# A turned row in a logits bank, and the gate's product on GpSimd, in an attention stage

## The diff under test

The row of 1/sum of passes 0 to 12 goes to a bank of logits, the one that the first head of the pass after next uses (bank 0). Before it TensorE waits for VectorE's reading of the third head of the next pass, which used that bank last, and the first head of the pass after next waits for ScalarE's copy of the row. In passes 13 to 17 the row stays in the rotation of banks 4 and 5. The product with the gate moves, in all passes, from VectorE to GpSimd, ahead of the sums of squares.

```diff
+def row_in_logits(n):
+    return n < SMALL_PASS - 1
+
-TURN_BANK_USERS = [step for step in attention_order() if step[0] in ("turn", "row")]
+TURN_BANK_USERS = [(kind, n) for kind, n in attention_order() if kind == "turn" or (kind == "row" and not row_in_logits(n))]

 def turn_bank(kind, n):
+    if kind == "row" and row_in_logits(n):
+        return logits_bank(GROUP * (n + 2))
     return 4 + TURN_BANK_USERS.index((kind, n)) % 2
...
                 elif kind == "out":
                     t0, r = tile_at(PASSES[n][0])
+                    pool.wait_ge(o_norm_done, n + 1)
+                    pool.wait_ge(zb_in[PASSES[n][1]], 16 * (n // 2 + 1))
+                    if n >= 1:
+                        pool.wait_ge(yb_out, 16 * n)
+                    pool.tensor_tensor(y_b[:, 0:GROUP * r].rearrange("p (h t) -> p h t", h=GROUP),
+                                       o_norm[:, 0:GROUP * r].rearrange("p (h t) -> p h t", h=GROUP),
+                                       silu_zb[:, :, 0:r], ALU.mult).then_inc(yb_done, 1)
                     pool.wait_ge(o_sq_done, n + 1)
...
+                if n % GROUP == 0 and p_ >= 2 and row_in_logits(p_ - 2):
+                    pe.wait_ge(row_read, p_ - 1)
...
                     pe.wait_ge(inv_done, n + 1)
-                    wait_turn_bank("row", n)
+                    if row_in_logits(n):
+                        pe.wait_ge(logits, GROUP * (n + 1) + 3)
+                    else:
+                        wait_turn_bank("row", n)
...
-                    dve.wait_ge(o_norm_done, n + 1)
-                    dve.wait_ge(zb_in[g], 16 * (n // 2 + 1))
-                    if n >= 1:
-                        dve.wait_ge(yb_out, 16 * n)
-                    V.tensor_tensor(y_b[:, 0:GROUP * rows_].rearrange("p (h t) -> p h t", h=GROUP),
-                                    o_norm[:, 0:GROUP * rows_].rearrange("p (h t) -> p h t", h=GROUP),
-                                    silu_zb[:, :, 0:rows_], ALU.mult).then_inc(yb_done, 1)
```

## What the kernel has to compute

```python
def dsa_block(q, iq, iw, q_pos, k_all, v_all, ik_all, topk):
    ...
    logits = jnp.einsum('bthgd,btkhd->bthgk', qg, kg) * (HEAD_DIM ** -0.5)
    logits = jnp.where(valid[:, :, None, None, :], logits, neg)
    p = jax.nn.softmax(logits, axis=-1)
    o = jnp.einsum('bthgk,btkhd->bthgd', p, vg)
    return o.reshape(B, Tq, D_ATT)

def layer(...):
    ...
    yb = rms_norm(ob.astype(dt), g_b) * jax.nn.silu(zb)
    y = jnp.concatenate([ya, yb], axis=-1) @ w_out
```

## Baseline

| what | before |
|---|---|
| median of 3 runs | 1106.31 us |
| the profiled execution, its own time | 1103.76 us |
| its span | 1102.0 us |
| busy: PE, DVE, ACT, POOL | 92%, 74%, 46%, 35% of the span |
| chain that ended last: PE, DVE, issue, ACT | 52%, 23%, 15%, 5% |
| granted TensorE clock, mean | 0.975 |
| attention, 697 to 912 us: PE busy, by stretch | 30.2 of 33, 43.1 of 50, 60.5 of 68, 23.7 of 32, 29.2 of 32 us |

### Profiler output for the unedited kernel

The page is one execution under the profiler, slowest core; times in us unless marked ns, Lnnn a source line. Parts: engine busy times, 40 slices in busy tenths (PEclk is TensorE's granted clock), DMA queues, the critical chain, the costliest instruction groups (busy, mean ns, idle before and its releaser), DMA issues.

```text
span 1102.0 us, 15924 instructions
## 1 busy us (share of the span) xinstructions
PE 1015.3 (92%) x5658; PEld 903.1 (82%) x5658; DVE 819.0 (74%) x1463; ACT 504.6 (46%) x845; POOL 382.0 (35%) x247
## 2 busy tenths in 40 slices
PE   5989898899999999999999996888899689999995
PEld 3679766799989999999999996666777578888873
DVE  1577699999998989999999995666676426543345
ACT  4433365422123577777775334767767424111111
POOL 0222365412111355554547472234332323222120
PEclk9989899999999999999999998999999899999998
DMA  9612001123233222222222621343332327232221
GB/s 298 203 43 68 20 1 41 40 79 111 87 99 104 62 70 76 82 82 82 71 67 81 198 85 63 97 109 98 96 97 68 102 61 239 72 118 88 77 68 57
DMA packets 128277, 100.74 MB, mean 91 GB/s; under 512 B 12176, under 2 KB 119200, under 8 KB 128224
## 3 DMA queue, kind: packets, MB, share of 16 engines
q1 hardware_dynamic: 128224, 100.04, 30.9%
HBM read 74.04 MB, written 25.99 MB: 91 GB/s over the span
## 4 chain that ended last, share of the span: by engine, by line
PE 52%; DVE 23%; issue 15%; ACT 5%; DMA 2%; SPq 1%; POOL 1%; DVEq 1%; ACTq 0%
PE ps L579 15%; PE ps L580 15%; PE ps L581 15%; DVE scores L2042 6%; DVE best L2038 5%; PE ps L1754 2%; DVE hidden L2086 2%; DVE conv L2064 2%; DVE scores L2002 2%; PE ps L1484 2%; PE ps L1469 1%; DMA q_raw<-q_scratch 1%; DVE mult L2081 1%; DVE pt_lo L2203 1%; DMA x_in<-in_x_prompt 1%
## 5 line engine op out<-in xcount | busy, mean ns | idle before, releaser
L579 PE MATMUL ps<-h_hi,w_hi 128*128 128x364 f32 (+1 forms) x984 | 327.1, 332 | 4.8 <-DVE h_lo L1940 4.1
L580 PE MATMUL ps<-h_lo,w_hi 128*128 128x364 f32 (+1 forms) x984 | 325.7, 331 | 0.0
L581 PE MATMUL ps<-h_hi,w_lo 128*128 128x364 f32 (+1 forms) x984 | 325.3, 331 | 0.0
L898 POOL TENSOR_TENSOR w_lo<-w_raw,w_hi 128x1024 fp32r<-128x1024 f32 (+1 forms) x41 | 102.0, 2489 | 316.8 <-ACT w_hi L1091 234.6
L579 PEld LDWEIGHTS ps<-h_hi,w_hi 128*128 128x128 f32 (+1 forms) x984 | 185.9, 189 | 6.5 <-issue 4.2
L580 PEld LDWEIGHTS ps<-h_lo,w_hi 128*128 128x128 f32 (+1 forms) x984 | 186.1, 189 | 1.5
L581 PEld LDWEIGHTS ps<-h_hi,w_lo 128*128 128x128 f32 (+1 forms) x984 | 185.6, 189 | 0.7
L2042 DVE MATCH_REPLACE8 scores<-best,scores 128x512 f32<-128x512 f32 (+6 forms) x204 | 172.3, 856 | 0.0
L2038 DVE MAX8 best<-scores 128x8 f32<-128x512 f32 (+6 forms) x204 | 162.9, 860 | 1.8
L1106 ACT ACTIVATE stage<-ps 128x364 f32<-128x364 f32 (+1 forms) x66 | 29.6, 473 | 142.3 <-PE ps L581 134.4
L1010 POOL TENSOR_TENSOR y_lo<-y_raw,y_hi 128x1024 fp32r<-128x1024 f32 (+1 forms) x18 | 42.7, 2371 | 124.7 <-ACT y_hi L1363 124.7
(11 more groups left out here) (251 smaller groups left out, 2013.3 us busy)
## 6 DMA issues: line engine op xcount, KB each, us to landing
w_raw<-in_w_in SPq DMA_DIRECT2D x40, 512.0 KB, 4.7
w_mod_raw<-in_w_mod SPq DMA_DIRECT2D x8, 1024.0 KB, 12.1
y_raw<-y_scratch SPq DMA_DIRECT2D x16, 512.0 KB, 4.3
wo_raw<-in_w_out SPq DMA_DIRECT2D x10, 512.0 KB, 5.1
q_scratch<-stage SPq DMA_DIRECT2D x8, 546.0 KB, 3.7
y_scratch<-y_a SPq DMA_DIRECT2D x8, 546.0 KB, 3.6
zb_scratch<-stage SPq DMA_DIRECT2D x8, 546.0 KB, 4.5
x_in<-in_x_prompt SPq DMA_DIRECT2D x8, 512.0 KB, 8.1
```

What stands on the lines that cost most here:

```text
L579: nc.tensor.matmul(out, w_part_hi, x_hi, start=first, stop=False)
L580: nc.tensor.matmul(out, w_part_hi, x_lo, start=False, stop=False)
L581: return nc.tensor.matmul(out, w_part_lo, x_hi, start=False, stop=last)
L898: pool.tensor_tensor(w_lo[:, slot, :, 0:width], w_raw[:, slot, :, 0:width], f32(w_hi[:, slot, :, 0:width]), ALU.subtract).then_inc(w_lo_do ...
```

## On the chip

Change in run time: +0.37%.

The change makes the kernel slower by 0.37%: 1107.97 us against 1103.91 us (medians of 20 runs each), ratio 1.0037 with a 95% interval of 1.0021 to 1.0052. That is about 4.1 us more, where 4.6 us less was forecast. The forecast started from 1106.3 us, the median of the three runs known then; with all 20 runs the kernel before stands at 1103.9 us.

A forecast was written before the change was run, and what follows sets the result against it. The prediction took TensorE to set the pace in attention, with ScalarE as the rival limit at boundaries. 1106.3 - 9 + 4.2 gave about 1101.5 us; it predicted 1101.7 us, range 1097 to 1106.5 us.

The forecast's parts named there:

- most of the 6.9 us goes, and I take a quarter of the 9.1 us with it: At pass changes, TensorE's 6.9 us wait for ScalarE's row copy mostly goes, plus 2.3 us of waits for low parts.
- 9 us of gain: Attention stage: 6.9 us from the row, 2.3 us from low parts and 0.5 us from VectorE, about 9.7, counted as 9.
- The gain from VectorE's lost product: At pass boundaries, the 0.7 us product no longer stands ahead of VectorE's next low part, bringing perhaps 0.5 us.
- The loss in the short passes: GpSimd's products of passes 12, 13, 14 end about 0.5, 0.7, 3 us later, delaying query loads: 4.2 us lost.
- After the last pass TensorE still has a projection to do, which covers the later sums: After attention, TensorE's remaining projection hides the later sums, so no loss was counted there.
- The way to the other side that the prediction named: Boundary bank waits become ScalarE waits: 3 us gained, short passes cost 5, giving 1108.3 us; slower by over 0.2%: 0.11.

## Looking back

### Why the prediction was wrong

**The main cause.** The product of gate and output on GpSimd costs more than the row brings. Moved alone it made the kernel 7.4 us slower (ratio 1.0067, 1.0045 to 1.0089); the row moved alone made it 3.6 us faster (0.9967, 0.9949 to 0.9985). The cost sits in the last six passes and behind them: with those six products back on VectorE and the other twelve on GpSimd, the changed kernel took 1101.4 us and was faster than before (0.9977, 0.9956 to 0.9998). A product that ends late holds back the loads of queries behind it in the DMA queue (passes 12 to 17 take 3.8 us longer, 66.2 against 62.4 us), and the last one holds up the stage behind attention by 2.1 us.

**The step that failed: "most of the 6.9 us goes, and I take a quarter of the 9.1 us with it".** The forecast added up TensorE's waits at the change of passes, 6.9 us for ScalarE's copy of the turned row and 9.1 us for low parts, and counted 9 us of gain (6.9 + 2.3 + 0.5 for VectorE's lost product, rounded down). The row alone brought 3.6 us. Its wait did vanish, but a wait for low parts took its place. These are the waits from `o_norm` of pass 0 to that of pass 12, where the row has moved, before:

```profile
PE ps L1754 <- ACT inv_rows L1407: 6.9, 6, 1.6
PE ps L1754 <- DVE pt_lo L2203: 6.2, 7, 1.2
```

And after:

```profile
PE ps L1770 <- DVE pt_lo L2222: 13.2, 11, 1.7
```

That is 13.1 us before and 13.2 us after (13.1 us with the row alone). At each of the six boundaries where TensorE waited for the row, it now waits for a low part, and no shorter. The four waits of 1.2 us for low parts at other boundaries stayed as they were, so the quarter of the 9.1 us didn't come either. The boundary from pass 10 to pass 11 is one of the six. Before:

```profile
811.85 0.61 ACT L1291 ACTIVATE q_hi<-q_raw 128x512 fp32r<-128x512 f32 x1
812.37 1.04 ACT L1312 ACTIVATE woa_hi<-wo_raw 128x1024 fp32r<-128x1024 f32 x1
813.31 0.57 ACT L1407 ACTIVATE inv_rows<-ps 128x512 f32<-128x512 f32 x1
...
813.94 0.66 PE L1754 MATMUL ps<-ident,probs_b 128*128 128x128 f32 x4 [1.61 <-ACT inv_rows L1407]
...
815.87 0.68 DVE L2213 TENSOR_TENSOR o_norm<-ps,inv_rows 128x512 f32<-128x512 f32 x1
```

After the change, at the same boundary:

```profile
807.91 0.61 ACT L1305 ACTIVATE q_hi<-q_raw 128x512 fp32r<-128x512 f32 x1
808.43 1.04 ACT L1326 ACTIVATE woa_hi<-wo_raw 128x1024 fp32r<-128x1024 f32 x1
809.38 0.57 ACT L1421 ACTIVATE inv_rows<-ps 128x512 f32<-128x512 f32 x1
809.86 0.58 ACT L1407 ACTIVATE pt_hi_last<-ps 128x512 fp32r<-128x512 f32 x1
...
811.23 0.65 PE L1770 MATMUL ps<-ident,probs_b 128*128 128x128 f32 x4 [1.69 <-DVE pt_lo L2222]
...
811.68 0.68 DVE L2232 TENSOR_TENSOR o_norm<-ps,inv_rows 128x512 f32<-128x512 f32 x1
```

ScalarE works through the last exponential, the queries, a block of weights and the row before it copies the high part behind which VectorE frees a bank. The row is out of the banks' rotation, but not out of ScalarE's order. TensorE stands 1.61 us before and 1.69 us after, and from ScalarE's query copy to `o_norm` it is 4.02 us before and 3.77 us after. A wait in the list names what came last; behind it stood another that came almost as late. Over passes 6 to 12, from one `o_norm` to the next, the seven long passes took 99.6 us before and 98.8 us after, so the row brings 0.1 us a pass there and not 0.7 us. That ScalarE's order sets this limit is read from the timelines and wasn't tried by a run.

**The gain from VectorE's lost product (0.5 us).** With the product alone on GpSimd passes 6 to 12 took 99.5 us against 99.6, so 0.1 us. It was small in the forecast and is smaller in the trace. One place gives more: in the trace of before TensorE stood 1.9 us at 865 us for logits behind VectorE's product of pass 13, which lasted 2.47 us, and with the product on GpSimd 0.2 us.

**The loss in the short passes (0.5 + 0.7 + 3 = 4.2 us): the path was right, and that the sum agrees is luck.** The forecast let the products of passes 12, 13 and 14 end later, and with them the loads of queries that stand behind them in the queue. From the start of `o_norm` to the end of the product it took 0.65 us more in pass 12, 0.85 us in pass 13 and 3.0 us in pass 14, close to the forecast. ScalarE's waits for these queries, 842 to 925 us, before and after:

```profile
ACT q_hi L1291 <- DMA q_raw<-q_scratch: 10.8, 3, 5.2
```

```profile
ACT q_hi L1305 <- DMA q_raw<-q_scratch: 15.0, 3, 6.3
```

They grew by 4.2 us, but one by one by 0.9, 2.2 and 1.1 us, not by the delays of the products. In pass 14 the load took 1.8 us less from its issue to ScalarE's copy (877.62 to 882.56 us, before 877.40 to 884.13 us); why isn't shown. The stretch from pass 12 to pass 17 grew by 3.8 us. That the queue's order makes the late product dear was shown by loading the queries ahead of the product's store: the waits fell to 0.2 us, the stretch from 66.2 to 51.7 us, and the kernel took 1092.7 us. With the queries first and the product on VectorE the stretch took 55.1 us, so the product on GpSimd then costs nothing there, in one trace of each, where in the old order it cost 4.3 us (66.2 against 61.9 us with the row alone).

What the forecast left out is the clock. In this stretch TensorE's granted clock is 0.95 before and 0.87 after, of full speed; with the two levels of 2.4 and 1.2 GHz that makes 2 x 0.05 x 62.4 = 6 us at the half level before and 2 x 0.13 x 66.2 = 17 us after, as estimates from these rows. In the changed kernel it fell three times: after TensorE had stood 3.8 and 3.5 us for low parts whose high parts ScalarE, waiting for queries, had not yet copied, and after a wait of 2.3 us for `q_lo`. Before, it fell once, at 875 us, after waits of 1.6 and 1.5 us; a wait of 2.9 us at 859 us passed without a fall. With the queries first and the product on GpSimd it stayed at 1.00. TensorE's busy time in the stretch, for the same instructions but one, is 51.3 us before and 54.4 us after, and the time it stands is 11.1 and 11.8 us; with the row alone the two are 52.3 and 9.7 us. So half or more of what this stretch lost is longer work and not longer standing, by one trace of each; no run separated the two. TensorE: Matmul & The Clock Gate of the Trainium skill ("HAM oscillation — how this bites in real kernels") describes such a DMA wait that puts TensorE back to half rate; the traces here agree, with 17 us at the half level where ScalarE's waits for the queries are 15.0 us and none where they are 0.2 us.

**"After the last pass TensorE still has a projection to do, which covers the later sums": wrong, by 2 us.** Before VectorE makes the gate's diagonals (`y_fin`) and splits the second half of `w_out`, it waits for the last sums, which the forecast had in view, and for the last product's store, which it had not. The timeline of the changed kernel:

```profile
918.05 3.23 DVE L2242 TENSOR_SCALAR y_fin<-ident,gate_cols 128x128 f32<-128x128 f32 x16 [8.27 <-DMA y_scratch<-y_b]
...
936.43 0.51 PE L586 MATMUL ps<-wob_hi,y_hi 128*128 128x512 f32 x1 [1.75 <-DVE wob_lo L2248]
```

GpSimd makes the product of pass 17 behind another low part of y. Its store is issued at 914.44 us, 5.4 us after the start of `o_norm`; before it was 1.7 us. The last sum ended at 916.2 us and the store landed at 918.05 us, so it was the store that held VectorE up. The diagonals start 9.0 us after the start of `o_norm`, where it was 6.3 us. The projection covers a part of that, and TensorE waits 1.75 us for `wob_lo`, where it waited for none. From the last `o_norm` to the end it is 194.0 to 194.2 us in the three traces with this product on GpSimd and 192.1 to 192.2 us in the five with it on VectorE. With the product of pass 17 alone put back on VectorE, the changed kernel took 1106.05 us, 1.9 us less, and its tail 192.1 us. The intervals of these two times overlap, so it is the tail in the traces that shows it. That run brings the sums forward too; that the store is what counts is read from the trace.

**The sum.** Forecast: 9 us gained, 4.2 us lost, the tail free. By the runs: 3.6 us gained (1.7 to 5.6) and 7.4 us lost (5.0 to 9.8). The way to the other side that the prediction named, the banks' waits turning into waits for ScalarE, with 3 us gained and 5 us lost in the short passes, is the mechanism that came, as far as the timelines show it. Its 1108.3 us is close to the measured 1107.97 us in part by luck: it starts from 1106.3 us, 2.4 us above the median of 20 runs, and leaves out the 2 us of the tail.

**What stays open.** The traces show about 1 us of the row's 3.6 us: 0.7 us in passes 6 to 12, and 0.5 us from pass 12 to pass 17. In the passes before, some microseconds at the half clock come and go from one execution to another, and hide or feign a gain of this size. The 2.6 us of the first stretch after hold one such stretch that the trace of before has at 715 to 719 us and the trace of after has not. In the one trace of the product alone passes 1 to 5 were 4.1 us longer than before, with three such spells; whether the product on GpSimd brings them on when the row stays in the rotation isn't shown.

### What to carry to other kernels

A wait removed is worth the distance to the next one behind it, so look at what the releaser's own engine was doing, and add up nothing from a list of waits before that. When a step moves to another engine, follow its result through every queue that waits for it in order: here a store stood ahead of loads that it had nothing to do with, and loading the queries first was worth 14.5 us of one stretch, more than the change itself could win or lose. Follow the last instance of the step into the next stage too.

### What the runs showed of the hardware

A product on VectorE can take far more than 0.7 us when GpSimd works beside it. In the trace of before, a low part on GpSimd and the product of pass 13 on VectorE:

```profile
862.26 2.37 POOL L1010 TENSOR_TENSOR y_lo<-y_raw,y_hi 128x1024 fp32r<-128x1024 f32 x1 [2.72 <-ACT y_hi L1363]
```

```profile
862.71 2.47 DVE L2219 TENSOR_TENSOR y_b<-o_norm,silu_zb 128x512 f32<-128x512 f32 x1
```

It took 2.47 us and ended 0.55 us after GpSimd's operation did (864.63 us). SBUF — State Buffer of the Trainium skill ("SBUF: two separate sides") says that VectorE and GpSimd share a pair of ports by an exclusive lock, which an operation on VectorE with two SBUF inputs needs; the trace agrees. VectorE's subtraction for a low part, with one input in PSUM, took 0.69 us at 799.26 us, beside a GpSimd operation of 2.38 us that began at 799.12 us.

With the queries loaded first, the short passes ran 3.4 us quicker with the product on GpSimd than with it on VectorE, in one trace of each (51.7 and 55.1 us). Of this, 3.1 us lie in the one pass behind a product that took 2.47 us on VectorE. The repeated runs don't separate the two kernels (1092.74 and 1095.54 us, with intervals that overlap).
